# A fused three-block kernel on one core: table stores moved to another queue, two more coefficient tiles made a stage earlier, four made in an idle stretch and read back

**Profile.** One profiled execution on the slowest core, in us unless ns is written; L12 is line 12 of the kernel. 1 busy time (PEld: TensorE's weight loads), 2 busy tenths in 40 slices (PEclk: granted clock), 3 DMA queues, 4 the chain that ended last, 5 costly groups with the idle time before them and its releaser, 6 DMA issues. The chain is left out here.

```text
span 1781.8 us, 28053 instructions
## 1 busy us (share of the span) xinstructions
PE 1564.0 (88%) x11286; PEld 1337.2 (75%) x11286; DVE 983.5 (55%) x1271; ACT 805.9 (45%) x1096; POOL 653.7 (37%) x503
## 2 busy tenths in 40 slices
PE   4669999799798889877676988997999999899998
PEld 0358888588687778776666986776999977589997
DVE  6334442288745256658534545663666656537665
ACT  2322223355413566665563334553554445445452
POOL 0059788499698922988002011411000010110000
PEclk9879999899899988978887999998999999999999
DMA  9946666455535565656967444422545422255441
GB/s 391 424 156 222 228 224 240 144 193 193 216 113 186 148 197 182 191 162 179 237 179 247 169 175 163 182 95 95 220 163 209 189 97 107 95 190 213 173 180 48
DMA packets 129641, 330.23 MB, mean 185 GB/s; under 512 B 31716, under 2 KB 83300, under 8 KB 113400
## 3 DMA queue, kind: packets, MB, share of 16 engines
q1 hardware_dynamic: 124598, 302.10, 48.3%
q10 hardware_dynamic: 4932, 26.59, 4.2%
HBM read 290.03 MB, written 38.62 MB: 184 GB/s over the span
## 5 line engine op out<-in xcount | busy, mean ns | idle before, releaser
L2998 PE MATMUL ffn_ps<-ffn_x_lead,w_lead 128*128 128x256 f32 x672 | 188.4, 280 | 1.1 <-DVE w_rest L3077 1.1
L2998 PE MATMUL ffn_ps<-ffn_x_lead,w_rest 128*128 128x256 f32 x672 | 188.6, 281 | 0.0
L2998 PE MATMUL ffn_ps<-ffn_x_rest,w_lead 128*128 128x256 f32 x672 | 188.3, 280 | 0.0
L399 POOL TENSOR_TENSOR w_rest<-resident_ring,w_lead 128x2048 fp32r<-128x2048 f32 x7 | 32.1, 4584 | 420.5 <-ACT w_lead L395 230.1
L3077 DVE TENSOR_TENSOR w_rest<-resident_ring,w_lead 128x2048 fp32r<-128x2048 f32 x42 | 96.1, 2292 | 83.7 <-ACT w_lead L3042 83.7
L363 PE MATMUL qkvz_ps<-qkvz_w_lead,h_lead 128*128 128x512 f32 x320 | 125.8, 393 | 4.7 <-POOL h_rest L643 4.7
L280 DVE TENSOR_TENSOR qkvz_w_rest<-resident_ring,qkvz_w_lead 128x2048 fp32r<-128x2048 f32 x20 | 52.9, 2645 | 135.8 <-ACT qkvz_w_lead L274 135.8
L2998 PEld LDWEIGHTS ffn_ps<-ffn_x_lead,w_lead 128*128 128x128 f32 x672 | 126.1, 188 | 2.2 <-issue 1.5
L2998 PEld LDWEIGHTS ffn_ps<-ffn_x_rest,w_lead 128*128 128x128 f32 x672 | 126.4, 188 | 0.7
L2998 PEld LDWEIGHTS ffn_ps<-ffn_x_lead,w_rest 128*128 128x128 f32 x672 | 126.3, 188 | 0.0
L363 PE MATMUL qkvz_ps<-qkvz_w_lead,h_rest 128*128 128x512 f32 x320 | 125.5, 392 | 0.0
(11 more groups left out here) (518 smaller groups left out, 4549.6 us busy)
## 6 DMA issues: line engine op xcount, KB each, us to landing
resident_ring<-in_ffn_gu SPq DMA_DIRECT2D x22, 2048.0 KB, 9.0
ffn_wd<-in_ffn_down SPq DMA_DIRECT2D x22, 1024.0 KB, 4.9
resident_ring<-in_ada_w SPq DMA_DIRECT2D x8, 2048.0 KB, 14.8
xc<-s_q_scratch SPq DMA_DIRECT2D x128, 128.0 KB
resident_x<-in_s_bT SPq DMA_DIRECT2D x64, 256.0 KB
resident_ring<-in_attn_w_in ACTq DMA_DIRECT2D x8, 2048.0 KB, 10.8
s_W_scratch<-resident_x SPq DMA_DIRECT2D x64, 256.0 KB, 3.8
resident_ring<-in_s_w SPq DMA_DIRECT2D x32, 512.0 KB, 4.8
```

What stands on the lines that cost most here:

```text
L399: self.core.nc.gpsimd.tensor_tensor(self.slots[1][0], self._raw(r), self.slots[0][0].bitcast(F32), ALU.subtract).then_inc(self.rest_made, 1)
L2998: last = nc.tensor.matmul(ps[s][f][:, m, :], w_part[w][m][:, k, f * P:(f + 1) * P], x_part[x][:, k, :], start=(k, w, x) == (0, 0, 0), stop ...
```

**Starting point.**

- time, median of 3 (lowest to highest): 1783.63 us (1779.68 to 1785.64)
- profiled execution: its time, its span: 1783.63 us, 1781.8 us
- busy share of the span, PE / DVE / ACT / POOL: 88% / 55% / 45% / 37%
- mean granted TensorE clock: 0.928
- HBM traffic over the span: 184 GB/s
- modulation stage: 0 to 98 us
- stage after attention: about 479 to 574 us
- S5 stage: from 574 us

**Computes.**

```python
# block 0 is attention, block 1 is S5
mod = silu(c) @ ada_w[i] + ada_b[i]; shift, scale, gate = split(mod, 3)
h = x * (1 + scale) + shift
pz = h @ w_in[i]; p, z = pz[..., :-E_WIDTH], pz[..., -E_WIDTH:]
y = attention_mixer(p, ...)  # i == 0
y = s5_mixer(p, ...)         # i == 1
x = layer_norm(alpha * x + gate * ((y * silu(z)) @ w_out[i]), ln_g[i], ln_b[i])

# inside s5_mixer, for both directions
abar = exp(lam * dt); bbar = ((abar - 1) / lam) * b
h[t] = abar * h[t-1] + bbar @ u[t]       # complex states, 64 per group of 16 channels
y[t] = real(c @ h[t])
out = g * sigmoid(g @ glu_w + glu_b), g = gelu(y_fw + y_bw + d * u)
```

**Modification.** Four things move. The stores of the S5 tables go from the sync engine's DMA queue to ACT's, so that the loads of the first two attention weight tiles no longer stand behind them. In the stage after attention POOL makes 12 quads in place of 10, and the prefetch of S5 weights stands before quad 9 of 12 in place of quad 8 of 10 (counted from 0). In the S5 stage POOL makes quads 0 to 15 in the ring; between quads 5 and 6 it makes quads 16 to 19 into another tile and they are stored in `s5_V`, from which quads 16 to 31 are then loaded. Two ACT copies for each channel block, into `b_fw` and `b_bw`, become direct loads from HBM, and in each step the sync queue issues the lag stores after the unit, weight, `u` and `z` transfers and no longer before them.

```diff
+ADA_BB_AFTER = 10                        # ACT's turn g after which it waits for bb and stores it
@@ modulation, sync
-                tab_stores(sp)           # waits for the tables, then stores p, a, bb
                 for s in range(2):
                     sp.wait_ge(mm_done, NT - 2 + s)
                     core.load(sp, s, d["attn_w_in"][s])
-                tab_stored(sp)
+                tab_stores(sp)           # now only waits until all is stored
@@ modulation, scalar
+                    if g == ADA_BB_AFTER:
+                        tab_bb_store(act)
@@ s5_tables
             level(4, banks[0][:, 0:2, :]).then_inc(emptied, 1)
+            act.wait_ge(emptied, 7)
+            act.dma_start(d["s5_p"], ptab[:]).then_inc(stored, 16)
+            act.dma_start(d["s5_a"], apow[:]).then_inc(stored, 16)
+    def bb_store_on_scalar(act):
+        act.wait_ge(bb_made, 4)
+        act.dma_start(d["s5_bb"], bb[:]).then_inc(stored, 16)
     def stores_on_sync(sp):
-        sp.wait_ge(emptied, 7)
-        sp.dma_start(d["s5_p"], ptab[:]).then_inc(stored, 16)
-        sp.dma_start(d["s5_a"], apow[:]).then_inc(stored, 16)
-        sp.wait_ge(bb_made, 4)
-        sp.dma_start(d["s5_bb"], bb[:]).then_inc(stored, 16)
-    def all_stored(sp):
         sp.wait_ge(stored, 64)
@@ residual_normalized, sync
-                    if m == quads.count - 2:
+                    if m == 9:
                         sp.wait_ge(split.rest_made, 2 * split.groups * split.halves)
                         following(sp)
@@ class EarlyQuads
-    FIRST = 22
+    FIRST = 20
+    IDLE = 4
+    MADE = FIRST - IDLE
@@ s5_mixer
-        MADE = EarlyQuads.FIRST
+        MADE, IDLE = EarlyQuads.MADE, EarlyQuads.IDLE
@@ s5_mixer, sync
                     sp.dma_start(b_all[:, s, :, 0:P], b[:, :, cols]).then_inc(b_landed[s], 16)
+                    sp.dma_start(b_fw[lo, s, :, 0:P], b[lo, :, cols]).then_inc(b_landed[s], 16)
+                    sp.dma_start(b_bw[hi, s, :, 0:P], b[hi, :, cols]).then_inc(b_landed[s], 16)
                 for n in range(STEPS + 1):
-                    if is_ct(kl):        # first thing of a step
-                        sp.wait_ge(l_kept, kl + 1)
-                        for j in range(4):
-                            sp.dma_start(lagged[kl]..., lags[32 * j:32 * j + SG]).then_inc(lag_stored, 16)
...
                     if is_ct(kl):        # after the unit, weight, u, z and g transfers
+                        sp.wait_ge(l_kept, kl + 1)
+                        for j in range(4):
+                            sp.dma_start(lagged[kl]..., lags[32 * j:32 * j + SG]).then_inc(lag_stored, 16)
...
+                    if 6 <= n < 6 + IDLE:
+                        i = n - 6
+                        sp.wait_ge(e_made, 2 * (i + 1))
+                        sp.dma_start(d["s5_V"][i]..., e_V[:, i % 2]...).then_inc(e_stored[i % 2], 16)
@@ s5_mixer, gpsimd
                 for r in range(MADE):
+                    if r == RING:
+                        for i in range(IDLE):
+                            idle_quad(i)     # the six instructions of a quad, into e_V
@@ s5_mixer, scalar
-                def direct(k):
-                    act.wait_ge(b_landed[k % 2], 16 * (k // 2 + 1))
-                    sc.activation(b_fw[lo, k % 2, :, 0:P], b_all[lo, k % 2, :, 0:P], ACT.Copy)
-                    sc.activation(b_bw[hi, k % 2, :, 0:P], b_all[hi, k % 2, :, 0:P], ACT.Copy).then_inc(b_copied, 1)
```

More of the change, by code:

```diff
@@ L484, in modulation @@
         tiles = [core.tile(0), core.tile(1), third]
-        (tab_loads, tab_b, tab_scalar, tab_stage, tab_empty, tab_tensor, tab_vector, tab_bbar, tab_stores, tab_stored) = s5_tables(core, ph)
+        (tab_loads, tab_b, tab_scalar, tab_stage, tab_empty, tab_bb_store, tab_tensor, tab_vector, tab_bbar, tab_stores) = s5_tables(core, ph)
         def may_keep(eng, g):
@@ L1337, in bbar_on_vector @@
             chain.run(v.tensor_tensor(bb[:, 1, gs, :], bb[:, 1, gs, :], bt[:, 1], ALU.add))
+    def bb_store_on_scalar(act):
+        act.wait_ge(bb_made, 4)
+        act.dma_start(d["s5_bb"], bb[:]).then_inc(stored, 16)
     def stores_on_sync(sp):
-        sp.wait_ge(emptied, 7)
-        sp.dma_start(d["s5_p"], ptab[:]).then_inc(stored, 16)
-        sp.dma_start(d["s5_a"], apow[:]).then_inc(stored, 16)
-        sp.wait_ge(bb_made, 4)
-        sp.dma_start(d["s5_bb"], bb[:]).then_inc(stored, 16)
-    def all_stored(sp):
         sp.wait_ge(stored, 64)
-    return loads_on_sync, b_on_scalar, on_scalar, stage_on_scalar, empty_on_scalar, on_tensor, on_vector, bbar_on_vector, stores_on_sync, all_stored
+    return loads_on_sync, b_on_scalar, on_scalar, stage_on_scalar, empty_on_scalar, bb_store_on_scalar, on_tensor, on_vector, bbar_on_vector, stores_on_sync
 WB = 2
@@ L1440, in turn @@
             sp.wait_ge(self.made, 2 * n + c + 1)
-            sp.dma_start(self.core.d["s5_V"][n][:, c], self.v[n % 2][c][:]).then_inc(self.out[n % 2][c], 16)
+            sp.dma_start(self.core.d["s5_V"][self.IDLE + n][:, c], self.v[n % 2][c][:]).then_inc(self.out[n % 2][c], 16)
         if n % 2 and n // 2 + 2 < self.count // 2:
@@ L1565, in s5_mixer @@
         c_landed, V_landed = [[sem(f"{n}{s}") for s in range(4)] for n in ("c_landed", "V_landed")]
-        b_copied = sem("b_copied")
-        MADE = EarlyQuads.FIRST
+        MADE, IDLE = EarlyQuads.MADE, EarlyQuads.IDLE
+        e_in, e_made = sem("e_in"), sem("e_made")
+        e_stored = [sem(f"e_stored{s}") for s in range(2)]
+        e_V = hs[:].rearrange("p c g s -> p (c g s)").rearrange("p (s c x) -> p s c x", s=2, c=2)
+        e_tab = core.x[:, 1, :].rearrange("p (q t c g) -> p q t c g", q=2, t=CH, c=2)
+        e_cc = gb[:].rearrange("p k (c n) -> p k c n", c=2)
         spilled, g_in, g_lead_made, g_rest_made, gate_lead_made, gate_rest_made = [sem(n) for n in "spilled g_in g_lead_made g_rest_made gate_lead_made gate_rest_made".split()]
@@ L1623, in _ @@
                     k, kl = n - OUT, n - LAG
-                    if is_ct(kl):
-                        sp.wait_ge(l_kept, kl + 1)
-                        for j in range(4):
-                            sp.dma_start(lagged[kl].rearrange("m (q j) w -> j m q w", j=4)[j], lags[32 * j:32 * j + SG]).then_inc(lag_stored, 16)
+                    if n == 1:
+                        sp.wait_ge(spilled, 16)
+                        sp.wait_ge(mod.turned, KT)
+                        for q in range(2):
+                            sp.dma_start(core.x[:, 1, q * 512:(q + 1) * 512], d["s5_p"][:, 2 + q].rearrange("p t c g -> p (t c g)")).then_inc(e_in, 16)
+                        for i in range(IDLE // 2):
+                            sp.dma_start(e_cc[:, i], d["s5_cA"][MADE // 2 + i]).then_inc(e_in, 16)
                     for u in units(n):
@@ L1656, in _ @@
                     if is_ct(kl):
+                        sp.wait_ge(l_kept, kl + 1)
+                        for j in range(4):
+                            sp.dma_start(lagged[kl].rearrange("m (q j) w -> j m q w", j=4)[j], lags[32 * j:32 * j + SG]).then_inc(lag_stored, 16)
                         if kl + 2 < CT:
@@ L1674, in _ @@
                                                                  ap=[[NCH, CH], [CH * NCH, SG * CG], [1, NCH]])).then_inc(ub_landed[(n - 1) % 3], 16)
-                    if kl == 0:
-                        sp.wait_ge(spilled, 16)
-                        sp.wait_ge(mod.turned, KT)
+                    if 6 <= n < 6 + IDLE:
+                        i = n - 6
+                        sp.wait_ge(e_made, 2 * (i + 1))
+                        sp.dma_start(d["s5_V"][i].rearrange("p c x -> p (c x)"), e_V[:, i % 2].rearrange("p c x -> p (c x)")).then_inc(e_stored[i % 2], 16)
+                    if n == 6 + IDLE:
+                        for i in range(2):
+                            sp.wait_ge(e_stored[i], 16 * (IDLE // 2))
                     if is_ct(kl):
@@ L1703, in _, with idle_quad @@
                 tmp = vt[:].rearrange("p (g t n) -> p g t n", g=4, t=CH)
+                def idle_quad(i):
+                    r = MADE + i
+                    if i == 0:
+                        pool.wait_ge(e_in, 16 * (2 + IDLE // 2))
+                    if i >= 2:
+                        pool.wait_ge(e_stored[i % 2], 16 * (i // 2))
+                    gs = slice(r % 8 * 4, r % 8 * 4 + 4)
+                    power = lambda c: e_tab[:, r // 8 - 2, :, c, gs].rearrange("p t g -> p g t").unsqueeze(3).to_broadcast(shape)
+                    coef = lambda c: e_cc[:, i // 2, c, r % 2 * 64:r % 2 * 64 + 64].rearrange("p (g n) -> p g n", g=4).unsqueeze(2).to_broadcast(shape)
+                    for c in range(2):
+                        v = e_V[:, i % 2, c].rearrange("p (g t n) -> p g t n", g=4, t=CH)
+                        g.tensor_tensor(v, power(c), coef(0), ALU.mult)
+                        chain.run(g.tensor_tensor(tmp, power(1 - c), coef(1), ALU.mult))
+                        g.tensor_tensor(v, v, tmp, ALU.subtract if c else ALU.add).then_inc(e_made, 1)
```

(16 more changed lines are left out.)

**After the run.** New time over old: 1.0065, so slower.

The changed kernel took 1791.34 us (median of 18, 1783.27 to 1801.96), the kernel before 1780.72 us (median of 18, 1770.96 to 1785.64) beside it. The ratio is 1.0065, with a 95% interval of 1.0049 to 1.0081: slower by 11.6 us (0.0065 x 1780.72). I had forecast 8 us faster.

A forecast was written before the change was run, and what follows sets the result against it. The prediction took each stage to have its own limit: saturated DMA in modulation, POOL at the barrier after attention, waits for T in S5. It summed -7 + 14 - 15 = -8 us to 1776 us, between 1762 and 1791.

The forecast's parts named there:

- this term at 14 us: End of the stage after attention: two more quads put POOL 14.4 us behind and the barrier waits; 14 us lost.
- Modulation, 7 us gained by a second queue: End of modulation: DMA saturated, but with stores on a second queue bb lands earlier, attention weights last; 7 us gained.
- The S5 stage, 15 us gained: S5 stage: later lag stores overlap round trips, T is asked for earlier, DVE's scans shorten; 15 us gained of 23.8.
- the way to end slower: Quad and b loads eat the S5 gain, bb hardly earlier, POOL's 14 us almost alone: 1795 us; slower 0.23.

**Why the prediction was wrong.**

The main cause of the slowdown is POOL's work in the stage after attention. It was level there with ACT before the change (571.6 and 573.2 us), and two more quads of 7.2 us moved the stage's barrier back: the S5 stage began at 588.5 us instead of 574.1, while PE sat idle for 20.05 us ahead of it, against 6.09 us before the change. Those two quads alone, put into the kernel before, made it 13.3 us slower (ratio 1.0075, 1.0053 to 1.0097); the changed kernel with ten quads there again was level with the kernel before (0.9993, 0.9968 to 1.0019). The prediction had this term at 14 us. It failed in the other two terms, which were to outweigh it, and it left one out.

- **Modulation, 7 us gained by a second queue: the step failed.** The prediction had the bb store land earlier and the attention weights, which the end of the stage does not need, last. It gained nothing; the next stage started at 98.29 us against 98.37. What moved forward was the weights and not bb: no longer behind the stores, the two weight tiles landed at 81.6 and 86.6 us (before 92.0 and 97.1), and bb landed last, at 97.9 us as before. Besides, ACT was held: the issue of the p store on its queue took 16.79 us, in which ACT made no copy for PE and bb was not issued. That queue still carried the s_q store, issued at 48.23 us and 40.0 us in landing. From POOL's queue the three issues took 0.5 to 0.7 us each, so the hold belonged to ACT's queue; that s_q filled it is the likely reading, and was not tried by itself. Without that hold, with the stores on POOL's queue, the next stage still started only at 97.85 us. The DMA engines move 423 or 424 GB/s from 60 to 95 us in all three kernels, with nearly the same bytes, and bb lands among the last whichever queue it is on: issued at 74.89, 84.11 and 75.31 us, it landed 23.0, 13.7 and 20.6 us later. With the stores on POOL's queue s_q landed last of all, at 97.4 us. No run held the weights back until bb had landed, and in none of the three does the next stage start before the weights have landed, so whether another order could gain anything stays open. The Trainium skill, in "DMA: Bandwidth & Descriptors", "Queues, rings and completion order", says that each DMA engine serves the queue rows that it has work for in turn, packet by packet, and that completion does not follow the order of issue on one queue. The trace of before agrees with the second: bb, issued ahead of both attention weight tiles on the same queue, landed at 97.9 us, after them (92.0 and 97.1 us).
- **The S5 stage, 15 us gained: the step failed in its sign.** The prediction said that with the lag stores behind the u store the tile T, which PE's outputs wait for, would be asked for sooner, and that DVE's scans would get shorter. The scans did not (DVE's work on their tile is 146.1 us in the stage before and 146.7 after), and for T the opposite holds: the sync queue's wait for the lags to land grew from 1.8 to 23.6 us over the stage, and PE's waits for T, by name and as "issue", from 37.3 to 46.5 us. But that is not what cost the time: with the lag stores first again PE's waits for T fell to 25.0 us, its waits for the states rose from 11.7 to 20.4 us, and the kernel took 1794.45 us, no less than the 1791.34 us of the changed kernel. What cost was the added work that the prediction named only as the way to end slower: with the quads of the idle stretch and the direct loads of b taken back the kernel took 1782.4 us, 8.7 us less by the ratios (1.0016 against 1.0065). The traces agree in direction: the S5 stage is 379.0 to 384.3 us in the four that have this work, and 372.6 to 378.2 us in the four that do not. That it costs as traffic is the likely reading, not shown by itself: the DMA share over 260 us of the stage was 0.79 with it, 0.73 without, and 0.68 over 255 us of the kernel before, but taking it back also changed what POOL and ACT do, and PE's waits for T were still 45.4 us there.
- **What the prediction left out: 9 us gained outside the touched code.** The program clears its used semaphores, with a barrier, when a stage ends with more than 80. Before, the S5 stage ended with exactly 80; the change has three more there, and every later clear moved to another stage's end. Three unused semaphores in the kernel before made it 8.9 us faster (0.9950, 0.9931 to 0.9970). That the shift of the clears gains this is shown; the way from there to the time is in part a reading. With the clear behind the gate stage PE idled there for 4.99 us, without it for 3.92; in the five us of products behind the gap the granted clock was 0.50 (1.2 GHz) against 0.76 of full speed, and the stretch up to the even mixer's projection took 167.0 against 159.3 us. The Trainium skill, in "TensorE: Matmul & The Clock Gate", Part 1, says that the array runs at half or full rate by how busy it has been shortly before; the 0.50 behind the longer gap agrees. But the gap's length does not decide it alone: in the trace with the idle-stretch quads and the loads of b taken back the gap was 3.92 us too, and yet the clock behind it was 0.50 and the stretch took 167.3 us.

The sum closes within the intervals: 13.3 for the two quads, 0 for the stores and -8.9 for the clears make 4.4 us; the measured 11.6 us leave some 7 us for the S5 work, and taking its transfers back gave 8.7. How those 7 us divide between the idle-stretch quads and the loads of b stays open; they were only taken back together. The prediction's way to end slower, POOL's 14 us almost alone at 1795 us, came near the 1791.34 us partly by luck: the loss in the S5 stage and the gain from the clears, neither of which was in that sum, nearly cancel.

**What to carry to other kernels.**

When two engines reach a barrier level, work added to either is paid at that barrier. Here two quads of 7.2 us cost 13.3 us, and the later stage in which POOL has less to do gave at most a few us back (372.6 us against 377.2). A store moved to another queue gained nothing here, where the DMA engines were busy until the barrier and the loads that had stood behind the store went ahead of it: ask what moves up when something is taken out of a queue. Look at what the new queue still carries, too. Count what a change does to shared bookkeeping: three semaphores more moved three later clears, each with a barrier, to the ends of other stages.

**What the runs showed of the hardware that was not expected.**

The issue of one 1 MB store on ACT's queue took 16.79 us while a store issued there 17 us earlier was still in flight; on the sync queue it had taken 0.33 us, and on POOL's 0.72. In the other three traces with that store on ACT's queue its issue took 13.9 to 15.1 us. A gap of PE that was 1.07 us shorter (3.92 against 4.99 us) went with 7.7 us less in the 160 us behind it, with the same instructions, at a granted clock of 0.94 against 0.88 (PE busy 134.70 against 142.63 us). In the kernel with the idle-stretch quads and the loads of b taken back a gap of 3.92 us went with 167.3 us and 0.88, so the shorter gap alone does not bring the higher clock.
